# Hybrid decoder layer on eight cores: two more ring slots, gate rows spread by a load, and work moved between engines

### What does this kernel compute?

```python
h = rms_norm(x, norm1_g)
proj = h @ w_in
(cb, cc, cx, aq, ak, av, gq, gk, gv, gz, gb, ga) = jnp.split(proj, split_points, axis=-1)
...
# gated DeltaNet, per head h and chunk n
beta = jax.nn.sigmoid(beta_logit)
g = -jnp.exp(A_log) * jax.nn.softplus(a_logit + dt_bias)
gc = jnp.cumsum(g, axis=-1)
diff = gc[..., :, None] - gc[..., None, :]
decay = jnp.where(tril, jnp.exp(jnp.where(tril, diff, 0.0)), 0.0)
A = jnp.where(strict, jnp.einsum('bhncd,bhnsd->bhncs', k_beta, kc) * decay, 0.0)
T = jnp.eye(C) + A          # solved against k_beta * exp(gc) and v * beta
qk = jnp.where(tril, jnp.einsum('bhncd,bhnsd->bhncs', qc, kc) * decay, 0.0)
...
x = x + jnp.concatenate([yc, ya, yg], axis=-1) @ w_out
x = x + jnp.square(jax.nn.relu(rms_norm(x, norm2_g) @ w_up)) @ w_down
```

### What does the change do?

It does six things.

- `RING` grows from 22 to 24 slots of 512 KB. The memory comes from small tiles laid into others: the attention's queries, keys and values into `elim`, `e_gate` into `mix`, `upper` into `fm_b`, `band` into `q_all`.
- The gate rows no longer come from TensorE's 16 products. TensorE transposes the cumulated gates once (16 rows), VectorE copies them out, ScalarE's queue stores 8 KB to device memory and loads them back at chunk 53, broadcast to all partitions, as 1 MB into `du`.
- What VectorE did with the rows (`qk_dec`, and `below_add` less the rows) goes to GpSimd, at chunks 59 and 62. ScalarE's exponential of the rows goes to chunk 61.
- GpSimd builds the elimination's masks no longer at chunk 24 but at chunk 61 of its program, once the attention has used its tiles, between those two steps.
- The joins `U5` to `KS` move by one chunk, and one of the square sums from chunk 8 to 7.
- The parameters (`cols`) are loaded at chunk 10 instead of 8, the mask at chunk 24 instead of 8. The first loads of one chunk each reach to chunk 11 instead of 7.

```diff
-RING, LATE, HI, WORK = 22, 8, 6, 10
-FIRST_RING = 18
+RING, LATE, HI, WORK = 24, 8, 6, 10
+FIRST_RING = 20
-FIRST_PAIR, LAST_PAIRS = 8, 6
+FIRST_PAIR, LAST_PAIRS = 12, 6
...
-    MASKS_AT, OWN_AT = START[AT_A], CPB + 5
-    ROWS_AT = [51, 54]
+    MASKS_AT, OWN_AT = 61, CPB + 5
+    ROWS_AT, QROWS_AT, EG_AT, BELOW_AT = 53, 59, 61, 62
...
-    Y5_AT, U5_AT, Y6_AT, U6_AT = 92, 94, 96, 98
-    V0_AT, S_AT, KS_AT, V1_AT, O_AT, OSUM_AT, ROOT_AT = 100, 102, 104, 108, 110, 112, 114
+    Y5_AT, U5_AT, Y6_AT, U6_AT = 92, 95, 97, 99
+    V0_AT, S_AT, KS_AT, V1_AT, O_AT, OSUM_AT, ROOT_AT = 101, 103, 105, 108, 110, 112, 114
...
-        att_q = sb("att_q", [P, CT, OWN])
-        att_k = sb("att_k", [P, KV * S])
-        vals = sb("vals", [P, MT, KV * DA])
-        e_gate = sb("e_gate", [P, HG, OWN])
+        att_q = elim[:, 0:OW].rearrange("p (t s) -> p t s", t=CT)
+        att_k = elim[:, OW:OW + KV * S]
+        vals = elim[:, OW + KV * S:2 * NB].rearrange("p (m d) -> p m d", m=MT)
+        e_gate = mix[:, 2 * CT:4 * CT]
...
+        gate_rows = q_sq_all[0:UNITS, 2 * P:3 * P]
+        rows_dram = nc.dram_tensor("gate_rows", (UNITS, P), F32, kind="Internal").ap()
...
-        def own_rows():
-            return side_ps(0).rearrange("p (h m t) -> p h m t", m=MT, t=P)[:, :, 1, P - OWN:P]
+        own_rows = du[:].rearrange("p (h m) t -> p h m t", m=MT)[:, :, 1, P - OWN:P]
...
# GpSimd
+                if c == QROWS_AT:
+                    pool.wait_ge(gate_spread, 16)
+                    pool.wait_ge(gate_dve, 12)
+                    pool.tensor_tensor(qk_dec[:], own_rows, upper_add[:, P - OWN:P].unsqueeze(1).to_broadcast([P, HG, OWN]),
+                                       ALU.add).then_inc(gdn_qrows, 1)
+                    pool.wait_ge(gdn_qrows, 1)
+                    pool.tensor_tensor(qk_dec[:], qk_dec[:], spread(own_of(gcum), OWN), ALU.subtract).then_inc(gdn_qlog, 1)
+                if c == BELOW_AT:
+                    pool.wait_ge(gdn_eg, 1)
+                    for i in range(2):
+                        pool.tensor_tensor(group(du, i), over(below_add[:], HG), group(du, i),
+                                           ALU.subtract).then_inc(gdn_rows, 1)
                 if c == MASKS_AT:
-                    pool.wait_ge(chunk_done, c)
+                    pool.wait_ge(att_o, KV)
...
# ScalarE
+                if c == A_ROWS + 1:
+                    act.wait_ge(gate_copied, 1)
+                    act.dma_start(rows_dram, gate_rows).then_inc(gate_stored, 16)
+                if c == A_HEADS:
+                    act.wait_ge(gate_stored, 16)
+                if c == ROWS_AT:
+                    act.wait_ge(chunk_done, DU_USED)
+                    act.dma_start(flat(du[:]), rows_dram.rearrange("u t -> (u t)").partition_broadcast(P)).then_inc(
+                        gate_spread, 16)
-                for i in range(2):
-                    if c == ROWS_AT[i] + 1:
-                        act.wait_ge(gate_spread, i + 1)
-                        act.activation(e_gate[:, i * CT:(i + 1) * CT], own_rows(), ACT.Exp).then_inc(gdn_eg, 1)
+                if c == EG_AT:
+                    act.wait_ge(gate_spread, 16)
+                    act.wait_ge(gdn_qrows, 1)
+                    act.wait_ge(chunk_done, KDEC_USED)
+                    act.activation(e_gate[:], own_rows, ACT.Exp).then_inc(gdn_eg, 1)
...
# TensorE
+                if c == A_ROWS:
+                    pe.wait_ge(rstd_own_ready, 1)
+                    pe.transpose(side[0:UNITS, 3, 0:P], flat(gcum[:]), ident[:]).then_inc(gate_turned, 1)
...
-                    if c == ROWS_AT[i]:
-                        pe.wait_ge(rstd_own_ready, 1)
-                        if i:
-                            pe.wait_ge(gdn_rows, 1)
-                        for n in range(HG):
-                            u = i * HG + n
-                            rows = flat(gcum[:])[:, u:u + 1].to_broadcast([P, P])
-                            ins = product(head(side_ps(0), n), rows, ident[:])
-                        ins.then_inc(gate_spread, 1)
```

More of the change, by code:

```diff
@@ L157, in build @@
     G_EXP, G_LN, G_SUM, G_OWN, G_DEC = A_KV + 4, A_KV + 6, A_KV + 8, A_KV + 10, A_KV + 11
+    A_ROWS = A_KV + 12
     STAGED = CPB + 4
-    MASKS_AT, OWN_AT = START[AT_A], CPB + 5
     VALS_USED, DU_USED, KDEC_USED, Y_USED = 50, 52, 56, 68
-    ROWS_AT = [51, 54]
+    MASKS_AT, OWN_AT = 61, CPB + 5
+    ROWS_AT, QROWS_AT, EG_AT, BELOW_AT = 53, 59, 61, 62
     KT_AT, LN_SS_AT, LOG_AT, DEC_AT = [57, 61], 64, 66, 69
@@ L269, in build @@
         key_sums = sb("key_sums", [P, MT, KV])
-        upper = sb("upper", [P, P])
+        upper = fm_b[:].rearrange("p t s -> p (t s)")[:, 0:P]
         pair_ones = sb("pair_ones", [P, P])
         upper_add = sb("upper_add", [P, P])
-        band = sb("band", [P, S])
+        band = q_all[:].rearrange("p h t -> p (h t)")[:, 0:S]
         below_add = sb("below_add", [P, P])
@@ L325, in build @@
         gate_dve, gate_act, gate_pe = sem("gate_dve"), sem("gate_act"), sem("gate_pe")
-        gate_spread = sem("gate_spread")
+        gate_turned, gate_copied, gate_stored, gate_spread = (sem(n) for n in (
+            "gate_turned", "gate_copied", "gate_stored", "gate_spread"))
         att_sq, att_sum, att_ln, att_rs, att_qk = (sem(n) for n in (
@@ L519, in _ @@
                         xt_loaded[c], 16)
-                if c == CPB:
+                if c == CPB + 2:
                     sp.dma_start(cols_sb[:], cols).then_inc(cols_loaded, 16)
+                if c == START[AT_A]:
                     sp.dma_start(band[:], mask).then_inc(mask_loaded, 16)
@@ L850, in gdn @@
                         act.activation(side_ps(0), side_ps(0), ACT.Square).then_inc(gdn_ksquare, 1)
-                for i in range(2):
-                    if c == ROWS_AT[i] + 1:
-                        act.wait_ge(gate_spread, i + 1)
-                        act.activation(e_gate[:, i * CT:(i + 1) * CT], own_rows(), ACT.Exp).then_inc(gdn_eg, 1)
-                if c == ROWS_AT[1] + 2:
+                if c == EG_AT:
[3 more added lines that the diff above has]
+                    act.activation(e_gate[:], own_rows, ACT.Exp).then_inc(gdn_eg, 1)
                     act.wait_ge(gdn_qlog, 1)
@@ L911, in _ @@
             for c in range(CHUNKS):
-                if c == CPB:
+                if c == CPB + 4:
                     act.wait_ge(cols_loaded, 16)
@@ L977, in sum_squares @@
             def sum_squares(c):
-                for n, (at, to, other) in enumerate(((6, 5, 4), (8, 7, 6), (8, 7, 5))):
+                for n, (at, to, other) in enumerate(((6, 5, 4), (7, 7, 6), (8, 7, 5))):
                     if c == at:
@@ L1071, in side_work @@
                     dve.tensor_copy(rstd_own[:], side[:, 3, P:P + 1]).then_inc(rstd_own_ready, 1)
+                if c == A_ROWS + 1:
+                    dve.wait_ge(gate_turned, 1)
+                    dve.tensor_copy(gate_rows, side[0:UNITS, 3, 0:P]).then_inc(gate_copied, 1)
                 if c == A_Q + 4:
@@ L1173, in gdn @@
                 for i in range(2):
[L1174 to L1185, removed]
                     if c == KT_AT[i] + 1:
@@ L1455, in side_work @@
                         if kv == 0:
-                            pe.wait_ge(rstd_own_ready, 1)
+                            pe.wait_ge(gate_copied, 1)
                         else:
@@ L1541, in gdn @@
                             pe.wait_ge(gdn_ksq, 1)
-                        else:
-                            pe.wait_ge(gdn_rows, 2)
                         for n, (h, m) in enumerate(mine):
```

### What does the profiler show before the change?

One profiled execution on the slowest core, in us unless ns is written; L12 is line 12 of the kernel. 1 busy time (PEld: TensorE's weight loads), 2 busy tenths in 40 slices (PEclk: granted clock), 3 DMA queues, 4 the chain that ended last, 5 costly groups with the idle time before them and its releaser, 6 DMA issues.

```text
span 542.2 us, 6196 instructions; the slowest of 8 cores (531.2 to 542.2 us)
## 1 busy us (share of the span) xinstructions
PE 475.3 (88%) x2504; PEld 237.6 (44%) x2504; DVE 156.5 (29%) x325; ACT 126.7 (23%) x223; POOL 20.1 (4%) x37
## 2 busy tenths in 40 slices
PE   8999999999999997999999999966766667677666
PEld 7888955878644233565333333321221222122212
DVE  4777656456355898112120000000000000000000
ACT  5774544533242412323011010000000000000000
POOL 2000061000003000000000000000000000000000
PEclk9889889898999998899889999999999999999999
DMA  8999999968999999799999999999999999999995
GB/s 231 330 338 316 331 341 346 343 241 242 303 341 346 287 323 321 224 298 312 334 343 348 342 343 327 329 343 348 345 343 346 319 346 348 340 346 346 323 324 204
DMA packets 26668, 173.52 MB, mean 320 GB/s; under 512 B 2960, under 2 KB 3216, under 8 KB 7056
## 3 DMA queue, kind: packets, MB, share of 16 engines
q1 hardware_dynamic: 26496, 172.60, 95.2%
q10 hardware_dynamic: 144, 0.52, 0.3%
HBM read 172.85 MB, written 0.26 MB: 319 GB/s over the span
## 4 chain that ended last, share of the span: by engine, by line
DMA 54%; PE 38%; DVE 6%; issue 1%; ACT 1%; SPq 0%; DVEq 0%
DMA landing<-in_weights 27%; DMA work_landing<-in_weights 10%; PE main L1301 9%; DMA late_landing<-in_weights 9%; DMA hi_landing<-in_weights 9%; PE main L1294 7%; PE main L1296 6%; PE main L1295 6%; PE side L1517 3%; PE main L1306 2%; DVE elim L1170 1%; DVE elim L1166 1%; DVE q_all L1117 1%; PE main L1410 1%; DVE v_all L1213 0%
## 5 line engine op out<-in xcount | busy, mean ns | idle before, releaser
L1301 PE MATMUL side<-landing,h_late 128*64 128x512 f32 x272 | 65.0, 603 | 22.2 <-DMA landing<-in_weights 22.2
L1021 DVE TENSOR_TENSOR mix<-q_sq_all 128x256 f32<-128x256 f32 x16 | 6.8, 425 | 243.6 <-ACT q_sq_all L835 243.6
L1294 PE MATMUL main<-w_hi,h_both 128*128 128x512 f32 (+1 forms) x160 | 63.5, 397 | 1.1 <-DVE ring L955 1.0
L1296 PE MATMUL main<-w_hi,h_both 128*128 128x512 f32 (+1 forms) x160 | 62.0, 388 | 0.0
L1295 PE MATMUL main<-ring,h_both 128*128 128x512 f32 (+1 forms) x152 | 58.8, 387 | 0.0
L1301 PE MATMUL main<-landing,mix 128*64 128x512 f32 x192 | 48.6, 628 | 8.2 <-DMA landing<-in_weights 8.2
L842 ACT ACTIVATE tok<-side,rstd 128x512 f32<-128x512 f32 x16 | 11.0, 687 | 179.8 <-PE side L1301 179.8
L1301 PEld LDWEIGHTS side<-landing,h_late 128*64 128x64 f32 x272 | 17.7, 136 | 65.8 <-DMA landing<-in_weights 33.4
L1301 PE MATMUL main<-landing,h_late 128*64 128x512 f32 x168 | 43.5, 640 | 0.0
L936 DVE TENSOR_TENSOR ring<-landing,w_hi 128x1024 fp32r<-128x1024 f32 x27 | 32.6, 1222 | 22.6 <-ACT w_hi L654 22.3
L1294 PEld LDWEIGHTS main<-w_hi,h_both 128*128 128x128 f32 x160 | 32.3, 202 | 8.5 <-issue 3.6
(11 more groups left out here) (282 smaller groups left out, 472.8 us busy)
## 6 DMA issues: line engine op xcount, KB each, us to landing
landing<-in_weights SPq DMA_DIRECT2D x88, 1024.0 KB, 15.2
late_landing<-in_weights SPq DMA_DIRECT2D x24, 1024.0 KB, 15.2
work_landing<-in_weights SPq DMA_DIRECT2D x23, 1024.0 KB, 15.5
hi_landing<-in_weights SPq DMA_DIRECT2D x18, 1024.0 KB, 15.1
landing<-in_weights SPq DMA_DIRECT2D x11, 512.0 KB, 10.6
landing<-in_w_kv SPq DMA_DIRECT2D x4, 544.0 KB, 11.8
landing<-in_weights SPq DMA_DIRECT2D x2, 256.0 KB, 4.6
du<-in_x_t SPq DMA_DIRECT2D x2, 256.0 KB, 7.9
```

What stands on the lines that cost most here:

```text
L1021: dve.tensor_tensor(hid[:, f % 2], relu, relu, ALU.mult).then_inc(hid_ready, 1)
L1294: pe.matmul(o, hi, w_h, start=k == 0, stop=False)
L1296: return pe.matmul(o, lo, w_h, start=False, stop=k == KT - 1)
L1301: return pe.matmul(tiles(bank, CT)[rows], left, raw(c)[:, j * CT:(j + 1) * CT], start=first, stop=last)
```

### What were the times without the change?

| What | Value |
|---|---|
| median time of 2 runs | 545.1 us (545.05 to 545.16) |
| the profiled execution's own time | 544.21 us |
| span of its slowest core (core 6) | 542.2 us |
| spans of the 8 cores | 531.2 to 542.2 us |
| TensorE, VectorE, ScalarE, GpSimd busy | 475.3, 156.5, 126.7, 20.1 us |
| DMA | 173.52 MB, mean 320 GB/s, main queue 95.2% of the 16 engines' span |
| a load of 1024 KB, median from issue to landing | 15.2 us |
| `x_own`, 512 KB on ScalarE's queue, from issue to landing | 10.4 us |

### What was expected?

Behind about 245 us the weight stream was taken to bound the kernel, its end set by progress at the last pause. 545.1 us less 3.0 for the ring and 3.5 for TensorE's lead gave 538.6 us, range 534.0 to 543.5 us.

### Did it help?

New time over old: 0.9852, so faster.

| | Before | After |
|---|---|---|
| median | 545.11 us (8 runs, 544.56 to 547.16) | 537.5 us (9 runs, 535.78 to 539.54) |
| ratio, with its 95% interval | | 0.9852 (0.9831 to 0.9873) |
| the profiled execution's own time, span of core 6 | 544.21, 542.2 us | 538.86, 536.7 us |
| spans of cores 0 to 5 | 531.2 to 535.7 us | 526.8 to 529.7 us |
| bytes moved by core 6's DMA | 173.52 MB | 174.56 MB |

The kernel became 1.5% faster.

The account below looks back on a forecast made before the run.

Parts of the forecast that it names:

- the end follows from how far the stream has got at the later one: Weight stream: the end is set by TensorE's progress at the last pause plus the depth of the ring.
- The ring gains 1 MB, 3.0 us.: Weight ring: 1 MB more depth, at some 340 GB/s, takes 3.0 us off the end.
- the prediction's two terms: Ring's 3.0 us and TensorE's 3.5 us, each counted in full, 6.5 us together.
- TensorE loses 8.8 us.: TensorE between 130 and 144 us: dropping 32 passes of 0.275 us saves it 8.8 us.
- Only 2 to 5 us of it reach the last pause, say 3.5.: VectorE's elimination chain before the first join moves up 2 to 5 us; only that, say 3.5 us, reaches the last pause.
- The forecast that the wait there would grow: First join: the rest of TensorE's 8.8 us becomes a longer wait, where it already waited 2.8 us.
- With all of the 8.8 us counted: Case in which the elimination chain doesn't bind: the whole 8.8 us would count, giving 534 us.
- GpSimd's sum before the elimination: GpSimd's L639, at 165.5 us before: expected between 162 and 166 us, so up to 3 us earlier.
- The new load's 1 MB costs nothing, a later pause takes it in.: Gate rows' load near 140 us: its 1 MB costs the stream time, but the later pause absorbs it; counted at nothing.
- Moved parameters and respaced joins at nothing.: Parameter loads and joins: moving them counts at nothing, as TensorE hardly waits there.

### Why was the prediction right?

The time came out at 537.5 us where 538.6 us was predicted, and the side was right. But two terms of the sum were wrong and one was left out, and they nearly cancelled.

**Main cause.** The kernel ends when the weights have been streamed, and the stream lost time where no slot was free for the next load. In the kernel before, the slowest core's stream paused twice: around 105 to 137 us (254 GB/s) and at 170 to 245 us (296 GB/s). The change took the second pause away: 336 GB/s at 170 to 245 us, 3.0 MB more, all of it weights. The first pause stayed (251 GB/s), and up to 170 us the new load of 1.05 MB took the place of weights. The net of 1.9 MB is 5.6 us, and that core's span fell by 5.5 us. That two pauses matter, and that the end follows from how far the stream has got at the later one, is what the prediction said.

**"The ring gains 1 MB, 3.0 us."** Not tested alone against the changed kernel on one chip. Together with the products put back, a ring of 22 slots cost 3.45 us (534.59 against 531.14 us), where the prediction's two terms make 6.5 us. So the step that failed is that each of the two counts in full. On a chip where the changed kernel itself was not run, going back to 22 slots with the products already back cost 1.1 us (medians of five and four executions, 539.82 and 538.68 us). The deeper ring can't shorten the first pause. By the program's table of slots the loads of chunks 68 to 100 wait for the same chunk in both kernels, that of chunk 74 for chunk 50, because small tiles that the ring borrows have to be given back then and the late slots aren't open yet. Only the loads of chunks 102 to 134 are each two chunks further ahead, and most of those behind them.

**"TensorE loses 8.8 us."** Mis-sized. TensorE's 32 passes for the gate rows were priced at the sum of their durations of 0.275 us, and these overlap. The starts of the neighbours show 2.07 + 1.70 = 3.8 us, and putting the products back moved the next block by 3.7 us. The Trainium skill, page "TensorE: Matmul & The Clock Gate", section "Step-by-step: what each phase is for", states in its step on overlap that matmuls back to back follow one another faster than the latency of one. The trace agrees: 16 passes in 1.70 us are 0.106 us each, against 0.275 us of duration. Of the 3.7 us some 1.8 us reached the kernel's time with 22 slots (537.99 without the products, 539.82 us with them, five executions each).

**"Only 2 to 5 us of it reach the last pause, say 3.5."** Held as to TensorE's progress, partly by luck. The elimination's chain on VectorE ended 3.15 us earlier, and TensorE began the first join 3.15 us earlier. The forecast that the wait there would grow was wrong, since TensorE had won 4.2 us and not 8.8 us: it was 2.8 us before and after. (With all of the 8.8 us counted, the prediction's sum makes 533.3 us, where it said 534 us.) GpSimd's sum before the elimination, forecast at 162 to 166 us, started at 165.44 us.

**"The new load's 1 MB costs nothing, a later pause takes it in."** This step failed for the changed kernel. Once the savings had emptied the pause, a byte counted in full: 1 MB more, placed where no engine had to wait for it by much, cost 2.9 us (534.07 against 531.14 us). Seen from the changed kernel the broadcast of the gate rows, as large, should cost some 3 us too; the kernel without it was not tried. The nearest pair has 22 slots and the products: with the new load and the work moved to GpSimd the kernel took 534.59 us, without both 532.59 us. Saving and cost draw on the same pause, and whichever comes second finds it full or empty.

**"Moved parameters and respaced joins at nothing."** Failed. The small parts are the start, where the first loads stay single up to chunk 11, the parameters and the mask are loaded later and one square sum earlier, and the joins, which move by one chunk. On a chip with a granted clock of 1.00 at the start these parts alone made the kernel before 0.81% faster (ratio 0.9919, 0.9899 to 0.9938), 4.4 us. In the kernel before, chunk 8 is the first in a pair of 1 MB, and the parameters and the mask go out just ahead of it. With only the joins moved, so with the old start, ScalarE stood 2.15 us for it, TensorE 0.9 us for the square sum and 1.5 us for the low parts of a chunk, and TensorE came to the fourth block 1.8 us later than with all small parts. TensorE's waits were in the trace of before and were passed over as small (1.2 and 0.9 us on core 0, 1.0 us on core 6). On core 6 of the chip on which the result was measured, with its lower granted clock of 0.86 at 20 to 60 us, the fourth block starts at 72.30 us before and at 72.29 us after, so the start brought nothing on the core that set the time there. On core 0 of that chip it starts at 68.42 us before and at 67.27 us after.

So the prediction's number came near by luck, as its errors nearly cancelled: ring and products were put at 6.5 us and brought 3.45 us, the new load was put at nothing and costs 2 to 3 us by the two nearest pairs, and the small parts were put at nothing and brought 4.4 us. On the chip where these were measured side by side, the gain of 5.9 us divides into 4.4 us of the small parts (537.03 to 532.59 us), less 2.0 us for the new load with the work moved to GpSimd (to 534.59 us), and 3.45 us of ring and products (to 531.14 us). Everything but the small parts together is worth 1.5 us. How the fall of 7.6 us on the first chip, with its lower granted clock, divides was not measured. How the small parts share between start and joins is open: two executions with only the joins moved lie 1.8 us under two of the kernel before, and the start gave TensorE a lead of 1.8 us.

### What carries over to other kernels?

Where a stream of loads sets the end and pauses whenever its slots are full, add up the pauses first. Here earlier compute and a deeper ring drew on the same pauses and brought 3.45 us where their separate sums made 6.5 us, and an extra megabyte cost 2.9 us once the pauses were gone. Look for the pauses in the rate rather than in the busy share: 308 GB/s stood beside a share of 0.99. Take an engine's price from the starts of what stands around a group, not from the sum of its durations. And don't pass over a wait of one or two microseconds in the first 30 us of a busy TensorE: the lead of 1.8 us won there was still there at the join, at 203 us.

### What did the runs show of the hardware?

- Small operations of VectorE with both inputs in SBUF stood while GpSimd ran a subtraction on SBUF. A `tensor_tensor` of 128x16 took 2.08 and 2.22 us beside GpSimd's 4.69 us for two passes, and 0.18 and 0.17 us in the kernel before, where GpSimd was idle then. A `scalar_tensor_tensor` between them, about where one pass ended and the next began, took 0.16 us. The Trainium skill, page "SBUF — State Buffer", section "SBUF: two separate sides", states that VectorE with two SBUF inputs and a GpSimd operation that reads SBUF share one pair of ports, held for the whole instruction by whichever starts first. The trace agrees: GpSimd had started at 160.64 us, VectorE at 160.94 us. It cost next to nothing here, since GpSimd itself was busy up to 165.33 us and its next sum started at 165.44 us.
- The broadcast of 8 KB from device memory to all 128 partitions, 1 MB written, landed in 13.9 us beside the weights. A megabyte of weights took 15.5 us in the median, so this one load, which reads the same 8 KB 128 times, was not slower.
- The cores of one chip differ in granted clock. Cores 6 and 7 had 0.88 at 20 to 105 us where cores 0 to 5 had 0.97 to 0.98. In the kernel before, cores 0 to 5 showed hardly any first pause (DMA share 0.95 to 1.00 at 105 to 137 us, 0.79 on cores 6 and 7) and ended 6 to 11 us before core 6. On the three other chips the cores had 1.00 at 20 to 60 us, but for cores 6 and 7 in one profile (0.81).
